# The ada loads move from SyncE's queue to one that GpSimd issues

### Which function is being tuned?

```python
c_act = jax.nn.silu(c)
ada = (c_act @ w_ada + b_ada)[:, None, :]
sh1, sc1, gt1, sh2, sc2, gt2 = jnp.split(ada, 6, axis=-1)
h = _rms(x, g_norm1) * (1 + sc1) + sh1
proj = h @ w_in                                    # 2048 x 8256
...                                                # two attentions, gated and merged
x = x + gt1 * (merged @ w_out)
h2 = _rms(x, g_norm2) * (1 + sc2) + sh2
gate, up = jnp.split(h2 @ w_ffn_in, 2, axis=-1)
x = x + gt2 * ((jax.nn.silu(gate) * up) @ w_ffn_out)
```

### What was edited?

The `ada.load` calls in SyncE's program are taken out, those before and between the products and those beside the steps. GpSimd gets a program of its own that issues all 208 loads in order, each after the same wait on `ada_used` as before.

```diff
         def sp(eng, u, s):
             sp0(eng, u, s)
-            ada.load(eng, min(ada_slots.get((g, u, s), 0), ada.per * len(ada.blocks) - ada.loads))
+            pass
...
         def _(sp):
             first_loads(sp)
-            ada.load(sp, 2 * ada.per + AHEAD)
             for g in g_in:
                 sync_gemm(sp, g)
-            ada.load(sp, ada_slots[None, 0, 0])
             sync_gemm(sp, g_psb)
             sync_gemm(sp, g_uq)
             sync_gemm(sp, g_ukv)
-            ada.load(sp, ada_slots[None, 0, 1])
             sync_gemm(sp, g_pmla)
...
+        @block.gpsimd
+        def _(pool):
+            ada.load(pool, ada.per * len(ada.blocks))
```

### What did one profiled run look like?

The page is one execution under the profiler, slowest core; times in us unless marked ns, Lnnn a source line. Parts: engine busy times, 40 slices in busy tenths (PEclk is TensorE's granted clock), DMA queues, the critical chain, the costliest instruction groups (busy, mean ns, idle before and its releaser), DMA issues.

```text
span 3014.7 us, 33630 instructions
## 1 busy us (share of the span) xinstructions
PE 2693.0 (89%) x12265; PEld 2208.1 (73%) x12265; DVE 1701.1 (56%) x2218; ACT 1174.0 (39%) x1467; POOL 0.2 (0%) x4
## 2 busy tenths in 40 slices
PE   3688999685987999999999989957899999999998
PEld 2466777564766888888888868855888888888886
DVE  4456787766775776544544534356655455545444
ACT  1242333423333444444433444341545444444443
POOL 0000000000000000000000000000000000000000
PEclk8799999797998999999999999978999999999999
DMA  6467788273574787666655576600056666666564
GB/s 231 150 200 238 251 272 279 87 247 119 188 242 153 255 274 231 192 188 188 198 194 194 182 218 191 178 1 1 19 185 198 188 189 192 188 188 185 193 195 161
DMA packets 298308, 559.32 MB, mean 186 GB/s; under 512 B 22656, under 2 KB 43472, under 8 KB 297552
## 3 DMA queue, kind: packets, MB, share of 16 engines
q1 hardware_dynamic: 287152, 545.86, 57.4%
q10 hardware_dynamic: 11040, 11.92, 1.2%
HBM read 555.60 MB, written 2.11 MB: 185 GB/s over the span
## 4 chain that ended last, share of the span: by engine, by line
PE 62%; DVE 3%; ACT 1%; ACTq 1%; issue 0%; DVEq 0%
PE ps L435 57%; PE ps L1308 1%; PE ps L1775 0%; PE ps L1926 0%; PE ps L470 0%; ACTq L1541 0%; PE ps L1955 0%; DVE nst L1971 0%; DVE xc L1644 0%; DVE pb L1986 0%; PE ps L1929 0%; PE ps L1937 0%; PE ps L1611 0%; PE ps L1957 0%; DVE w_lo L404 0%
## 5 line engine op out<-in xcount | busy, mean ns | idle before, releaser
L404 DVE TENSOR_TENSOR w_lo<-raw,w_hi 128x1024 fp32r<-128x1024 f32 x846 | 1034.7, 1224 | 1092.3 <-PE ps L435 870.5
L375 ACT ACTIVATE w_hi<-raw 128x1024 fp32r<-128x1024 f32 x846 | 895.8, 1062 | 1415.8 <-PE ps L435 604.7
L435 PE MATMUL ps<-w_hi,xt_hi 128*128 128x512 f32 x2496 | 1001.8, 401 | 116.4 <-DVE w_lo L404 116.2
L435 PE MATMUL ps<-w_hi,xt_lo 128*128 128x512 f32 x2496 | 988.0, 396 | 0.0
L435 PE MATMUL ps<-w_lo,xt_hi 128*128 128x512 f32 x2496 | 987.4, 396 | 0.0
L435 PEld LDWEIGHTS ps<-w_hi,xt_hi 128*128 128x128 f32 x2496 | 478.0, 191 | 244.4 <-DVE w_lo L404 76.2
L435 PEld LDWEIGHTS ps<-w_hi,xt_lo 128*128 128x128 f32 x2496 | 477.7, 191 | 103.0
L435 PEld LDWEIGHTS ps<-w_lo,xt_hi 128*128 128x128 f32 x2496 | 478.7, 192 | 96.2
L435 PE MATMUL ps<-w_hi,ht_hi 128*128 128x512 f32 x704 | 274.6, 390 | 0.0
L435 PE MATMUL ps<-w_hi,ht_lo 128*128 128x512 f32 x704 | 274.0, 389 | 0.0
L435 PE MATMUL ps<-w_lo,ht_hi 128*128 128x512 f32 x704 | 273.9, 389 | 0.0
(11 more groups left out here) (344 smaller groups left out, 1602.8 us busy)
## 6 DMA issues: line engine op xcount, KB each, us to landing
raw<-in_w_in SPq DMA_DIRECT2D x208, 512.0 KB, 4.3
raw<-in_w_ffn_in SPq DMA_DIRECT2D x176, 512.0 KB, 4.5
ada_raw<-in_w_ada SPq DMA_DIRECT2D x144, 512.0 KB, 4.0
raw<-in_w_ffn_out SPq DMA_DIRECT2D x88, 512.0 KB, 4.2
raw<-in_w_gate SPq DMA_DIRECT2D x88, 512.0 KB, 3.6
raw<-in_w_up SPq DMA_DIRECT2D x88, 512.0 KB, 4.4
raw<-in_w_down SPq DMA_DIRECT2D x88, 512.0 KB, 3.6
raw<-in_w_out SPq DMA_DIRECT2D x64, 512.0 KB, 3.7
```

Source lines behind the costliest of these rows:

```text
L375: act.activation(w_hi[:, w % HI, :, :], raw[:, w % RAW, :, :], ACT.Copy).then_inc(hi_ready, 1)
L404: dve.tensor_tensor(w_lo[:, w % LO, :, :], raw[:, w % RAW, :, :], w_hi[:, w % HI, :, :].bitcast(F32), ALU.subtract).then_inc(raw_used, 1)
L435: mm = pe.matmul(bank[t][:, :], g.lhs(part, g.k0 + 2 * s + k, t), weights[:, k, :], start=(s == 0 and k == 0 and n3 == 0), stop=(s == g.S ...
```

### What were the times without the change?

| | |
|---|---|
| median of three runs (lowest, highest) | 3021.77 us (3010.93, 3024.58) |
| the profiled execution's own time; its span | 3016.52 us; 3014.7 us |
| TensorE busy | 2693.0 us, 89% |
| VectorE busy | 1701.1 us, 56% |
| ScalarE busy | 1174.0 us, 39% |
| GpSimd busy | 0.2 us |
| queue 1 (SyncE's loads) | 545.86 MB, 57.4% of the DMA engines' span |
| queue 10 (ScalarE's loads) | 11.92 MB, 1.2% |
| HBM traffic over the span | 185 GB/s |

### What was expected?

With the ada wait out of the weights' queue, DMA bandwidth was taken as the next limit. Projection 55 plus later products 15 minus start 5 gave 65 us saved, 2957 us, range 2900 to 3015.

### What happened to the run time?

New time over old: 0.9508, so faster.

The changed kernel takes 2872.7 us (median of four runs, 2867.66 to 2878.25) against 3023.18 for the kernel before: ratio 0.9508, 95% interval 0.9471 to 0.9545, faster by 150 us. The prediction was 2957, from 2900 to 3015.

What follows compares the result with a forecast made beforehand.

Steps and rivals of the forecast that it cites:

- the mechanism and the sign: In SyncE's one queue, weight loads stand behind ada loads waiting for VectorE's slots; removing that wait makes it faster, chance 0.74.
- the projection's term: Input projection, 50 to 510 us: 103.4 MB at 263 GB/s takes 67 us less, of which 55 are counted.
- the products behind the projection: After 510 us: 15 us won back of the 53.4 us that TensorE waits for weights.
- the start: At the kernel's start the first four weights compete with sixteen ada loads: about 5 us lost.
- The rival that did not come: GpSimd's loads land only every 5 us, holding weights: 40 us more at the start, 20 after, 3080 us; slower 0.15.

### Why the time fell by 150 us, and why the prediction of 2957 us was wrong

**The main cause.** In the kernel before, SyncE's one program held the weight loads behind the ada loads. Each ada load waits until VectorE has freed a slot, VectorE frees it only after splitting the weight two steps before, and so a weight left only after that: a closed loop in which none or one weight load was on its way for 291 of the projection's 484.6 us, though four buffers exist (119 of 377.8 after). The change takes the weights out of it. With GpSimd's queue kept and only SyncE's waits on the ada slots put back, the kernel took 2966.5 us, 94 of the 150 won; with the old single queue and the ada loads issued two slots later (AHEAD = 0) it took 2884.0, 135 us under the 3019.4 of the kernel before measured with it. So about two thirds is the wait, and neither a second queue nor GpSimd is needed for nine tenths of the gain.

**The other third.** With the same waits on one queue, but the weight issued ahead of the ada load that the wait also releases, the kernel took 2968.3 us, about what it took with the ada loads on GpSimd's queue and the waits put back. Before, a weight stood 0.41 us and 384 or 512 KB behind that load; its median time to landing in the projection fell from 4.8 to 4.2 us when it went first, and to 4.3 with GpSimd's queue and the waits. That both runs kept about 50 us for this one reason is argued from these like numbers, and whether the issue or the bytes in front weigh more was not tried.

**Right: the mechanism and the sign.** The prediction named SyncE's wait on ada slots (634.0 us in the first 1,500; 784.1 with the waits behind each block's first multiply-add, which it left out) as what made the weights late, and it is what the runs show.

**Wrong: the size of the projection's term.** It said that bandwidth would be the limit next, took the 263 GB/s of the best stretch as that limit, and counted 55 us. Measured, 106.8. Two things failed. First, 263 GB/s was what the old order of work asked for at a DMA share of 0.80, not what the engines can give: the changed kernel moves 290 GB/s through the projection. TensorE, not bandwidth, is now the limit, with 368.9 us busy of 377.8; its waits fell by 65.1. The contention that it allowed for fell on the ada loads: those of 384 KB land 5.6 us after issue (3.4 before), the weights 5.0 (4.8). Secondly, TensorE's slower work beside the gaps was given no term. The prediction read the granted clock of 0.77 beside the gaps and then turned bytes and waits alone into time. The same 1655 instructions kept TensorE busy for 410.4 us before and 368.9 after: 41.5 us that no row of waits holds. Some 30 of them are the clock (152 weight matmuls at its lower level, 1.2 GHz, before and 8 after, 427 ns apart instead of 227), most of the other 11 are matmuls that stand beside a wait and take some 360 ns. The granted clock went with the gaps: 0.92 with 74 us of the projection idle (before), 0.95 with 54 (waits put back) and with 55 (weight issued first), 0.97 with 23 and 0.98 with 16 (ada loads one and two slots later), 1.00 with 9 (the change). A low clock beside gaps is a second price of those gaps, read from busy time.

**Wrong: the products behind the projection.** 15 us were counted of 53.4 us of TensorE's waits, because the loads there are as large per step; the start of `ffn1`'s first turned pair moved 39 us more than the end of the projection did (138.7 against 99.8). The waits after the projection fell from 51.4 to 22.1 us, which is 29 of the 39, and TensorE's busy time in this stretch fell by 9.5 more (427.7 to 418.1). There too SyncE waited longer on ada slots (358.5 us from 535 to 1073.6) than on its weight buffers (99.0), so the change gave back 57% of TensorE's waits where the 15 us were 28%; large loads did not hold it back.

**Nearly right: the start.** Five us lost were predicted; the first weight matmul came 7.0 us later (57.4 for 50.4). With SyncE's waits back, so that the first weights again start late, it came at 52.4: about 5 us are the four weights competing with the first sixteen ada loads. VectorE's sixteenth slot tells the same: its last multiply-add starts at 40.1 us before, 46.4 after and 41.4 with the waits back. The other 2 us are not told apart from the spread, since the kernels on one queue start that matmul between 50.2 and 51.6.

**The rival that did not come.** GpSimd's loads landing only every 5 us would have given 3080. They do land later, 5.3 us (median) after issue where SyncE's took 3.9, but they overlap: two or more were on their way for 176 of the projection's 377.8 us, 32 of 484.6 before. VectorE waits 22.7 us in all for ada slots, 16.6 before. (The 96 slots that this rival counted until 510 us are 92 in the trace from 50 to 510.) The queue's kind in the profile, software_dynamic, agrees with what the Trainium skill says in "DMA: Bandwidth & Descriptors", section "SWDGE vs HWDGE vs iDMA", of descriptors computed in software on GpSimd; no run here shows the computing itself.

### What carries over to other kernels?

In these kernels SyncE's program order was its queue's order: a load that waited for a slow consumer held every load behind it. So compare each wait in a shared queue with the wait that the next load would have had by itself. Give a stream with its own pace its own issuer, or place its loads so late that their wait is over when the other stream's is, and send the load that the critical loop needs first. When such gaps are priced, count beside the waits the busy time that a full clock and unbroken work would give back, and do not take a rate reached below full share as the ceiling.

### What did the runs show of the hardware that was not expected?

**Rate.** From 60 to 420 us the changed kernel moves 290 GB/s on two queues, and one of its 9 us slices shows 382. The second queue is not the reason: one queue with the ada loads two slots later moves 282 in the same window and 383 in one slice. The kernel before moves 213, and at most 337 in one slice.

**The price of a load from GpSimd.** An issue takes GpSimd 722 ns (median, at most 838), where SyncE's took 368. The Trainium skill, "SBUF — State Buffer", section "Who interferes with whom", says that VectorE in a two-port mode contends with GpSimd, and that whichever of them comes second blocks fully. With VectorE busy for 314.4 of the projection's 377.8 us, the longest issue is 116 ns over the median, so no such stall shows in the issues. It is no test of that rule: VectorE's work there is almost wholly TENSOR_TENSOR and SCALAR_TENSOR_TENSOR, and no run shows in which mode they ran. Twice GpSimd was idle with no releaser in the trace (10.0 us in all); what that was stays open.

**The clock in the first attention.** The scores (128 x 128 and 128 x 256 matmuls on `kT`) took 31.8 us after and 24.0 before for the same work. Windows of that stretch, before:

```profile
759.80:783.80 24.00, 23.97 (x124) 16.86 (x125) 18.15 (x53) 8.80 (x34) 0.00 (x0) 1.00 0.51 153
```

After:

```profile
635.60:667.40 31.80, 31.80 (x125) 21.99 (x125) 18.40 (x53) 8.78 (x34) 4.33 (x6) 0.73 0.33 96
```

TensorE is busy throughout in both. In the trace of after, the same forms take 1.6 times as long from 637.9 to 654.8 us (0.63 for 0.39 us on a pair of 128 x 128); the granted clock there is 0.50, the level of 1.2 GHz, and then 0.99, that of 2.4. In the stretch of 33 us ahead of it TensorE was busy 9 us in either kernel. The one-queue kernel with the ada loads two slots later shows the longer form too (median 418 ns on `kT` with 64 rows, 374 before); the one with them one slot later does not (375), nor does the one with GpSimd's loads and SyncE's waits put back (374). So it is not GpSimd's queue; what decides it stays open. It takes some 8 us of the gain back in that execution.
